# Two row groups at a time for the index scores, and a later claim of the second output bank

### Which function is being tuned?

```python
score = jax.nn.relu(jnp.einsum('bqhd,bkd->bqhk', qi, kidx).astype(jnp.float32))
index = jnp.einsum('bqh,bqhk->bqk', wi, score) * idx_scale
index = jnp.where(_chunk_mask(qpos, kpos)[None], index, NEG)
_, sel = lax.top_k(index, topk)
```

```python
out_lat = jnp.concatenate([o_a, h_m[:, L:]], axis=-1) @ w_out
```

### What does the change do?

It has two independent parts. The index scores claim both score banks at once and issue the scores of two row groups alternately, then four of the eight key-projection steps. The even output projection, in its second to fourth slot, works through all eight steps of one bank before it claims the next; the first slot is issued in the order it had.

```diff
                 for t in range(NB):
                     kn = (t + 1) * P
-                    for g in range(4):
-                        b = claim("score")
-                        rows = slice(32 * g, 32 * g + 32)
+                    for g0 in (0, 2):
+                        banks = [claim("score") for _ in range(2)]
                         for j in range(2):
-                            last = pe.matmul(b[:, j * kn:(j + 1) * kn], qidx_t[rows, j, t * P:(t + 1) * P],
-                                             kidx_t[rows, 0:kn], start=True, stop=True)
-                        last.then_inc(filled["score"], 1)
-                        for c in (2 * g, 2 * g + 1):
+                            for g, b in zip((g0, g0 + 1), banks):
+                                rows = slice(32 * g, 32 * g + 32)
+                                last = pe.matmul(b[:, j * kn:(j + 1) * kn], qidx_t[rows, j, t * P:(t + 1) * P],
+                                                 kidx_t[rows, 0:kn], start=True, stop=True)
+                                if j == 1:
+                                    last.then_inc(filled["score"], 1)
+                        for c in range(2 * g0, 2 * g0 + 4):
                             last = pe.matmul(keys[:, t * S:(t + 1) * S], w[:, c, t * P:(t + 1) * P], h1[:, c, :],
                                              start=(c == 0), stop=(c == KC - 1))
...
             def slot_out(w):
-                b = [claim("outp") for _ in range(2)]
-
-                def half(lo, hi):
-                    for c in range(2):
-                        for k in range(lo, hi):
-                            last = pe.matmul(b[c][:, :], w[:, k, c * P:(c + 1) * P],
-                                             nq_t[:, k, :] if k < 4 else ym_t[:, k - 4, :], start=(k == 0), stop=(k == 7))
-                        if hi == KC:
-                            last.then_inc(filled["outp"], 1)
-
-                half(0, 4)
+
+                def part(b, c, lo, hi):
+                    for k in range(lo, hi):
+                        last = pe.matmul(b[:, :], w[:, k, c * P:(c + 1) * P],
+                                         nq_t[:, k, :] if k < 4 else ym_t[:, k - 4, :], start=(k == 0), stop=(k == 7))
+                    if hi == KC:
+                        last.then_inc(filled["outp"], 1)
+
                 if first[0]:
                     first[0] = False
+                    b = [claim("outp") for _ in range(2)]
+                    for c in range(2):
+                        part(b[c], c, 0, 4)
                     heads_turned()
                     got("turn", use["turn"])
-                half(4, KC)
+                    for c in range(2):
+                        part(b[c], c, 4, KC)
+                    return
+                for c in range(2):
+                    part(claim("outp"), c, 0, KC)
```

### What did one profiled run look like?

One profiled execution on the slowest core, in us unless ns is written; L12 is line 12 of the kernel. 1 busy time (PEld: TensorE's weight loads), 2 busy tenths in 40 slices (PEclk: granted clock), 3 DMA queues, 4 the chain that ended last, 5 costly groups with the idle time before them and its releaser, 6 DMA issues.

```text
span 1564.6 us, 27224 instructions
## 1 busy us (share of the span) xinstructions
PE 1483.2 (95%) x11491; PEld 1043.5 (67%) x11491; DVE 560.6 (36%) x1380; ACT 346.0 (22%) x804; POOL 99.4 (6%) x152
## 2 busy tenths in 40 slices
PE   7999999999999999999988999999899999999997
PEld 5687677876744767564357899989475666555554
DVE  2615413354255157253150111111356822333323
ACT  2322302133231132362040000000242313001000
POOL 0010100100300000220010000000200001000000
PEclk9999999999999999999999999999999999999999
DMA  9373763736965610655218999999591055999997
GB/s 295 105 221 111 231 187 98 238 113 197 296 203 149 203 54 28 216 187 193 83 64 335 374 397 398 391 400 409 184 368 57 1 189 200 384 391 376 388 383 285
DMA packets 189276, 367.06 MB, mean 235 GB/s; under 512 B 20140, under 2 KB 146952, under 8 KB 173312
## 3 DMA queue, kind: packets, MB, share of 16 engines
q1 hardware_dynamic: 172736, 323.30, 58.4%
q0 software_dynamic: 10544, 32.48, 6.5%
q10 hardware_dynamic: 5904, 9.98, 1.7%
HBM read 345.33 MB, written 20.41 MB: 234 GB/s over the span
## 4 chain that ended last, share of the span: by engine, by line
PE 84%; DVE 5%; DMA 5%; ACT 3%; issue 1%; SPq 1%; POOL 0%; POOLq 0%; ACTq 0%; DVEq 0%
PE ps_proj L664 29%; PE ps_score L1355 9%; PE ps_proj L1355 9%; PE ps_outp L1355 9%; PE ps_outp L664 7%; PE ps_outp L1293 4%; DMA ring<-in_exp_w 3%; PE ps_outp L1456 2%; PE ps_score L848 1%; PE ps_turn L827 1%; PE ps_proj L800 1%; PE ps_turn L664 1%; PE ps_proj L912 1%; PE ps_proj L1198 1%; PE ps_score L908 1%
## 5 line engine op out<-in xcount | busy, mean ns | idle before, releaser
L664 PE MATMUL ps_proj<-h_t,ring 128*128 128x256 f32 (+1 forms) x1184 | 322.8, 430 | 6.5 <-DVE h_t L2448 4.0
L664 PEld LDWEIGHTS ps_proj<-h_t,ring 128*128 128x128 f32 x1184 | 223.9, 191 | 97.2 <-issue 68.3
L1355 PE MATMUL ps_proj<-ring,arena 128*32 128x384 f32 (+2 forms) x1760 | 117.8, 380 | 7.4 <-ACT arena L2145 2.2
L1355 PE MATMUL ps_score<-ring,arena 128*32 128x384 f32 (+2 forms) x1760 | 115.9, 381 | 3.2 <-DMA ring<-in_exp_w 3.2
L1355 PEld LDWEIGHTS ps_proj<-ring,arena 128*32 128x32 f32 (+1 forms) x1760 | 102.1, 113 | 23.5 <-issue 12.3
L1355 PE MATMUL ps_outp<-ring,arena 128*32 128x384 f32 (+2 forms) x1504 | 112.7, 417 | 3.9 <-DVE arena L2805 2.1
L1355 PEld LDWEIGHTS ps_score<-ring,arena 128*32 128x32 f32 (+1 forms) x1760 | 98.5, 113 | 19.8 <-issue 9.3
L664 PE MATMUL ps_proj<-ring,h_t 128*128 128x256 f32 x448 | 100.4, 381 | 0.4 <-ACT arena L1980 0.4
L1355 PEld LDWEIGHTS ps_outp<-ring,arena 128*32 128x32 f32 (+1 forms) x1504 | 81.8, 114 | 27.5 <-DVE arena L2805 3.8
L664 PEld LDWEIGHTS ps_proj<-ring,h_t 128*128 128x128 f32 x448 | 84.0, 190 | 15.7 <-issue 4.8
L1771 ACT ACTIVATE arena<-ps_proj 128x512 f32<-128x512 f32 (+1 forms) x68 | 38.5, 569 | 247.8 <-PE ps_proj L664 240.6
(11 more groups left out here) (405 smaller groups left out, 1883.1 us busy)
## 6 DMA issues: line engine op xcount, KB each, us to landing
ring<-in_exp_w SPq DMA_DIRECT2D x138, 1024.0 KB, 11.2
ring<-in_ada_w SPq DMA_DIRECT2D x48, 1024.0 KB, 6.1
ring<-in_w_in SPq DMA_DIRECT2D x30, 1024.0 KB, 6.7
arena<-in_exp_w SPq DMA_DIRECT2D x24, 1024.0 KB, 19.2
ring<-in_even_w_in SPq DMA_DIRECT2D x12, 1024.0 KB, 6.4
ring<-in_w_out SPq DMA_DIRECT2D x8, 1024.0 KB, 10.9
row_store<-in_exp_w SPq DMA_DIRECT2D x8, 1024.0 KB, 18.7
x_t<-in_exp_w SPq DMA_DIRECT2D x16, 512.0 KB, 17.4
```

The lines of the kernel that those rows point to most:

```text
L664: last = pe.matmul(out, w, a, start=(i == 0), stop=(i == len(pairs) - 1))
L1355: last = pe.matmul(b[p0:p0 + pn, c0:c0 + wn], x_of(p0, lo, pn), w(w0, wn), start=first and p0 not in strip[:i], stop=done and p0 not in st ...
```

### How fast was the old version?

| | us |
|---|---|
| median of 3 runs | 1566.86 |
| lowest and highest | 1566.84, 1567.57 |
| span of the profiled execution | 1564.6 |
| TensorE busy in it | 1483.2 |
| DVE busy | 560.6 |
| ACT busy | 346.0 |

### What did the forecast say?

TensorE, busy 95% of the span, was taken to bound the kernel. Index scores (8.3 us) plus output projection (2.7) saved 11.0, so 1566.86 - 11.0 = 1555.9 us; range 1553.5 to 1561.5.

### Did it help?

New time over old: 0.9917, so faster.

| | before | after |
|---|---|---|
| median, runs on one chip side by side (us) | 1567.21 | 1557.24 |
| lowest and highest (4 runs each) | 1566.84, 1570.09 | 1553.98, 1560.55 |
| profiled execution (us) | – | 1557.26 |
| its span (us) | 1564.6 | 1555.6 |
| TensorE busy in it (us) | 1483.2 | 1471.5 |

The ratio on record is 0.9917, with a 95% interval of 0.9896 to 0.9937: 0.83% faster. The medians of the table are 10.0 us apart, 0.64%, which lies inside that interval. One execution of before beside the first repeat took 2545.31 us at a mean granted clock of 0.553; it is left out of every number here. The forecast was 1555.9, so 11.0 us less than 1566.86.

A forecast was written before the change was run, and what follows sets the result against it.

The forecast's parts named there:

- The index stage: Index scores of two row groups overlap, so the second group is free: 4.16 us saved a layer, 8.3 in two.
- Rival A: In the index scores, row groups don't overlap: only 3.2 + 2.7 = 5.9 us saved, 1561.0 us; chance 0.07.
- The step behind the weight loads: In packed index scores, loads for different row groups don't queue; eight in line would take 0.86 us.
- The emptying: Index score banks in query block 1 empty by 2.37 to 2.45 us, TensorE asks at 2.99: slack 0.5, cost 0.
- Rival B: Emptying the banks bounds the index stage: four pairs of query block 1 lose 2.3 us, 1558.2 us; chance 0.05.
- The output projection: Claiming the second bank late removes 1.30 us at each of two slot boundaries, about 0.1 at the third: 2.7 us.
- The way to the end: Behind both changed places, transfers and later work move with TensorE, so the whole 11.0 us reaches the end.
- rival C: In the last stage, TensorE waits 11 us more for expert weights, taking the gain back: 1564 to 1567 us; chance 0.05.
- The scatter: Over the whole span, weight-DMA waits vary the time by 2 us each way, plus 0.4 between runs.
- Rival D: In the index stages, TensorE's clock drops from 2.4 to 1.2 GHz: +11.2 us, 1578 us, slower; chance 0.03.

The follow-up runs named there:

- the first repeat: The unaltered changed kernel run again beside the kernel before on another chip: median 1558.68 us (6 runs), ratio 0.9924 [0.9902, 0.9945].

### Why was the prediction right?

**The index stage** was forecast with blocks of 0.64, 1.06 and 1.93 and 11.1 us in all, and measured at 0.64, 1.06, 1.92 and 11.10, in both layers: 4.15 us less in each, 8.3 for the 8.3. The unit costs carried over because they came from the kernel's own streams, and the neighbours L848 and L1158 settled the overlap. Rival A is refuted by the pair of experiments: one row group in two banks gives the time in sequence, four groups in four banks the time of one. The step behind the weight loads, that loads for different row groups don't queue, holds as well; the four groups' sixteen loads pass with their matmuls in 0.66 us. The Trainium skill, "TensorE: Matmul & The Clock Gate", LDWEIGHTS (loading the stationary operand), gives a load its columns / 1.2 in ns, an estimate of 107 ns each and 1.7 us for sixteen in line; the measurement decides. That the loads stand in line was the prediction's own step: the page gives the time of one load, and the Key Properties named above say the opposite, so it was too much to say that the Trainium skill speaks against the overlap.

**The emptying.** The forecast had the second bank empty 2.37 to 2.45 us after the start; it was 2.25, since ACT's two relus overlap. Slack 0.7 instead of 0.5: cost nothing, as forecast. Rival B's mechanism, made on purpose, is real and was mis-sized: its count was four pairs, and it is one claim a layer, 1.4 us and not 2.3 (1.9 with what follows from it).

**The output projection** gave 1.29 (15.03 - 13.74) at each of two boundaries. At the third, where I put 0.1, slot 4 starts 14.8 us after slot 3 instead of 15.04 (763.83 - 748.79 before): 0.2. Sum 2.8 for 2.7.

**The way to the end** is the step that held in size but not as it was argued. The delay of 21.5 us arrived whole, so rival C in its form, a stream that comes when it comes, is refuted; the slack in front of it is nil. A lead is another matter than a delay: inside the second mixture of experts 1.2 of the four-group kernel's lead of 4.1 us went into weight waits, and a lead of 3.3 us that came up at the gate was paid back at the first expert's rows. So rival C's mechanism is there, at the size of 1 or 2 us and not of 11. I had written that intervals between later landmarks stay as they are. They don't: in the profiled pair the lead of 10.8 moves by up to 5 us either way, and the sum is 2 us short.

**The scatter.** I allowed 2 us each way, from the weight waits alone, and 0.4 us between runs for the rest. Fifteen executions of the change lie between 1553.5 and 1562.8, twenty-three of before beside them between 1566.8 and 1573.2. For single executions the term was too small by a factor of two or three (the three medians of the change, 1557.2, 1558.7 and 1558.3, lie closer together). What goes with the scatter, TensorE's time at the low clock, was not in the sum at all; that it is the main source is read from the table above, and no run tests it. The three comparisons have 10.0, 11.8 and 11.0 us between their medians, mean 10.9 for the 11.0. That this meets the sum to 0.1 us is partly luck, since each interval is 4 to 7 us wide and the way to the end takes a part of the lead; the times of the change lie 1.3 to 2.8 us above the 1555.9.

**Rival D** is refuted: the granted clock stays at 1.00 (2.4 GHz) in the packed stages (PE busy, PEld, DVE, ACT, POOL, clock, DMA share, GB/s):

```profile
52.90:64.20 11.30, 11.30 (x66) 8.49 (x66) 5.85 (x15) 4.08 (x9) 1.14 (x2) 1.00 0.32 96
254.50:266.00 11.50, 11.50 (x68) 8.55 (x67) 5.94 (x15) 4.11 (x10) 0.00 (x0) 1.00 0.31 91
```

### What carries over to other kernels?

Score matmuls of 32 rows took the same time for four row groups as for one: issue as many row groups back to back as there are free banks, whatever the order, and put the work that hides their emptying behind them in larger pieces, since each change of kind cost 0.2 us as well. Claim a bank when its first instruction is due, not with its neighbour's. And read a small gain from the stage in the trace: whole spans of one kernel differ by several us with the mean granted clock, so look at that clock beside every time.

### What did the runs show of the hardware?

Four row groups run as one: sixteen loads and matmuls in 0.66 us, with starts 0.01 us apart or less. Two groups do so in either order of issue: with one group's two heads issued ahead of the other's, the instruction issued fourth started seventh. Two row groups in one block save the second only if they are different groups; two banks of the same group save nothing (1.50 us, the sum).

An indirect scatter that is issued behind two 1 MB weight loads landed 12.9 to 13.7 us after its issue, and 3.4 to 3.7 when it went first, in thirteen profiles without exception. The 2.3 us that the gate ahead of it was faster were lost in that, and in some profiles up to 0.9 more.

A few thousandths of mean granted clock, 0.983 to 0.992 between executions of one kernel, go with 9 us of 1557; which of the two makes the other was not tested.
